# Hybrid decoder layer on 8 cores: contiguous weight runs, conditioning bias as columns, gated w_out made mid-way, first gate/up blocks in w_in's room

## What was changed

- w_ada, w_gate and w_up are laid out by the host so that each transfer reads one contiguous run per partition: 4096 f32 of w_ada (before, 8 runs of 512) and 1024 f32 of a gate or up block (before, 8 runs of 128).
- b_ada is no longer loaded for the eight chunks of shift and scale. It comes as 32 columns in one small transfer and is added to the finished columns; VectorE takes the diagonal straight from the PSUM bank, one pass less per chunk. The four gate chunks keep a bias row: two are loaded at the start, two behind the store of the first two gates.
- gate1 * w_out is made after "ada" 11, in the middle of the walk, in pieces of 128 rows: SyncE loads a piece, GpSimd multiplies it and SyncE stores it as bf16 to DRAM. At the walk's end one transfer brings all of it back (before, all eight loads and multiplications stood there).
- The room of w_in gets the first 22 gate/up blocks in place of w_down; the other 22 blocks and w_down follow when the walk is over.

```diff
-    wada_d = dram_in("w_ada", [D, 6 * D])
-    bada_d = dram_in("b_ada_b", [128, 6 * D])
+    wada_d = dram_in("w_ada", [12, 128, 4096])
+    bcol_d = dram_in("b_cols", [128, 32])
+    bgate_d = dram_in("b_gate_b", [128, 2 * D])
...
-    wg_d = dram_in("w_gate", [D, DFF])
-    wu_d = dram_in("w_up", [D, DFF])
+    wg_d = dram_in("w_gate", [NFC, 128, D])
+    wu_d = dram_in("w_up", [NFC, 128, D])
...
+        fgate = oT[:, 0:2048].bitcast(F32)
+        wst = [oT[:, 2048 + 2048 * i:4096 + 2048 * i].bitcast(F32) for i in range(2)]
+        wsb = [oT[:, 6144 + 1024 * i:7168 + 1024 * i] for i in range(2)]
...
-        spots = [rest0 + 512 * i for i in range(n_rest)] + [swa0 + 512 * i for i in range(n_swa)] + [xh0 + 512 * i for i in range(2)]
+        spots = [win0 + 512 * i for i in range(NFC)] + [rest0 + 512 * i for i in range(n_rest)] + [swa0 + 512 * i for i in range(n_swa)] + [xh0 + 512 * i for i in range(2)]
...
+        wd = [area(a, 512).bitcast(BF16) for a in spots[2 * NFC:3 * NFC]]
...
         def sync_program(e):
...
-            for s in [("ada", 2), ("ada", 3)] + steps:
+            for i in range(2):
+                e.dma_start(out=ba[i][:, :], in_=bgate_d[:, i * 512:(i + 1) * 512]).then_inc(l_ba[i], 16)
+            fold = -1
+            for s in steps:
                 if s[0] == "ada":
-                    b, j = plan[("ada", s[1] - 2)]
-                    e.wait_ge(free_[b], j + 1)
-                    e.dma_start(out=ba[s[1] % 2][:, :], in_=bada_d[:, s[1] * 512:(s[1] + 1) * 512]).then_inc(l_ba[s[1] % 2], 16)
...
+                    if s[1] == 11:
+                        fold = 0
                 elif s[0] == "nx" and s[1] + 2 < NTILE:
                     load_x(s[1] + 2)
+                    if 0 <= fold <= 4:
+                        if fold == 0:
...
+                            e.dma_start(out=fgate, in_=gates_d[:, 0:1024]).then_inc(l_gate[0], 16)
+                            for kc in range(2):
+                                e.dma_start(out=wst[kc], in_=wout_v[:, kc, :]).then_inc(l_wst[kc], 16)
+                        else:
+                            for kc in (2 * fold - 2, 2 * fold - 1):
+                                e.wait_ge(s_wob, kc + 1)
+                                e.dma_start(out=wob_d[:, kc * D:(kc + 1) * D], in_=wsb[kc % 2]).then_inc(st_wob[kc % 2], 16)
+                                if kc + 2 < 8:
+                                    e.dma_start(out=wst[kc % 2], in_=wout_v[:, kc + 2, :]).then_inc(l_wst[kc % 2], 16)
+                        fold += 1
...
-            for kc in range(8):
-                e.wait_ge(s_wob, max(0, kc - 1))
-                e.dma_start(out=wst[kc % 2], in_=wout_v[:, kc, :]).then_inc(l_wst[kc % 2], 16)
+            e.dma_start(out=wob3[:, :, :], in_=wob_d.rearrange("p (k c) -> p k c", k=8)).then_inc(l_wob, 16)
+            e.dma_start(out=gate_row, in_=gates_d[:, 1024:2048]).then_inc(l_gate[1], 16)
...
         def pool_program(e):
...
+            e.wait_ge(l_gate[0], 16)
+            for kc in range(8):
+                e.wait_ge(l_wst[kc % 2], 16 * (kc // 2 + 1))
+                if kc >= 2:
+                    e.wait_ge(st_wob[kc % 2], 16 * (kc // 2))
+                e.tensor_tensor(out=wsb[kc % 2], in0=wst[kc % 2], in1=fgate, op=ALU.mult).then_inc(s_wob, 1)
...
-            for fc in range(NFC):
-                e.dma_start(out=wd3[:, fc, :], in_=wd_v[:, fc, :]).then_inc(l_wd, 16)
-            e.wait_ge(l_gate[0], 16)
-            for kc in range(8):
-                e.wait_ge(l_wst[kc % 2], 16 * (kc // 2 + 1))
-                e.tensor_tensor(out=wob3[:, kc, :], in0=wst[kc % 2], in1=gate_row, op=ALU.mult).then_inc(s_wob, 1)
+            e.wait_ge(l_wob, 16)
+            for i in range(NFC):
+                load_block(i)
             b, j = plan[("oT", 31)]
             e.wait_ge(free_[b], j + 1)
-            for i in range(2 * NFC):
-                if i == n_first:
+            for i in range(NFC, 2 * NFC):
+                load_block(i)
+            for fc in range(NFC):
+                if fc == n_first:
...
+                e.dma_start(out=wd[fc], in_=wd_v[:, fc, :]).then_inc(l_wd, 16)
...
         def dve_program(e):
...
                 else:
-                    e.wait_ge(st_gate, 16 * gates_out[0])
                     vi = {0: 0, 1: 1, 3: 2, 4: 3}[vec]
-                    tt(modc[:, :], pt[:, :], ba[ci % 2][:, :], ALU.add).then_inc(freed, 1)
-                    tt(v3(dtmp[:, :], 4), v3(modc[:, :], 4), b3(identb[:, :], 128, 4, 128, 1), ALU.mult)._wait_ge(free_[b], j + 1).then_inc(s_dtmp, 1)
+                    if cols_done[0]:
+                        e.wait_ge(s_colv, cols_done[0])
+                    tt(v3(dtmp[:, :], 4), v3(pt[:, :], 4), b3(identb[:, :], 128, 4, 128, 1), ALU.mult).then_inc(freed, 1)
...
+            tt(colv[:, 0:16], colv[:, 0:16], bcol[:, 0:16], ALU.add).then_inc(s_colb, 1)
```

More of the change, by code:

```diff
@@ L260, in build_program @@
     y = nc.dram_tensor("y", [T_HALF, D], F32, kind="ExternalOutput").ap()
+    wob_d = nc.dram_tensor("w_out_gated", [128, 8 * D], BF16).ap()
     x1_d = nc.dram_tensor("x1_rows", [T_HALF, D], F32).ap()
@@ L318, in build_program @@
         colv = alloc(top, [128, 32])
+        bcol = alloc(top, [128, 32])
         a1 = alloc(top, [128, 8])
@@ L335, in build_program @@
         modc, dtmp = tail[2], tail[3]
-        wada_v = wada_d.rearrange("(k p) n -> p k n", p=128)
+        fgate = oT[:, 0:2048].bitcast(F32)
+        wst = [oT[:, 2048 + 2048 * i:4096 + 2048 * i].bitcast(F32) for i in range(2)]
+        wsb = [oT[:, 6144 + 1024 * i:7168 + 1024 * i] for i in range(2)]
         sA = ExitStack()
@@ L412, in build_program @@
         area = lambda a, n: arena_state["ar"][:, a:a + n]
-        wd3 = area(win0, 11264).bitcast(BF16).rearrange("p (k c) -> p k c", k=NFC)
         wob3 = area(early0, 4096).bitcast(BF16).rearrange("p (k c) -> p k c", k=8)
-        wst = [area(early0 + 4096 + 1024 * i, 1024) for i in range(2)]
         actT3 = area(early0, 5632).bitcast(BF16).rearrange("p (k t) -> p k t", k=NFC)
@@ L423, in build_program @@
         n_swa = (rest0 - swa0) // 512
-        spots = [rest0 + 512 * i for i in range(n_rest)] + [swa0 + 512 * i for i in range(n_swa)] + [xh0 + 512 * i for i in range(2)]
-        assert len(spots) >= 2 * NFC, len(spots)
+        assert early0 - win0 >= 512 * NFC
+        spots = [win0 + 512 * i for i in range(NFC)] + [rest0 + 512 * i for i in range(n_rest)] + [swa0 + 512 * i for i in range(n_swa)] + [xh0 + 512 * i for i in range(2)]
+        assert len(spots) >= 3 * NFC, len(spots)
         blocks = [area(a, 512).bitcast(BF16).rearrange("p (k c) -> p k c", k=8) for a in spots[:2 * NFC]]
-        n_first = min(n_rest, 2 * NFC)
-        wg_v = wg_d.rearrange("(k p) n -> p k n", p=128)
-        wu_v = wu_d.rearrange("(k p) n -> p k n", p=128)
+        wd = [area(a, 512).bitcast(BF16) for a in spots[2 * NFC:3 * NFC]]
+        n_first = min(n_rest - NFC, NFC)
         wd_v = wd_d.rearrange("(k p) n -> p k n", p=128)
         wout_v = wout_d.rearrange("(k p) n -> p k n", p=128)
-        l_cf, l_cb, l_const, l_cfm, l_constA, l_abias, l_wkv, l_wrest = [
-            sem("loaded_" + n) for n in ("cf", "cb", "const", "cfm", "constA", "abias", "wkv", "wrest")]
+        l_cf, l_cb, l_const, l_cfm, l_constA, l_abias, l_wkv, l_wrest, l_wob = [
+            sem("loaded_" + n) for n in ("cf", "cb", "const", "cfm", "constA", "abias", "wkv", "wrest", "wob")]
         l_wa = [sem("loaded_wa%d" % i) for i in range(3)]
@@ L446, in build_program @@
         st_gate = sem("stored_gates")
+        st_wob = [sem("stored_wob%d" % i) for i in range(2)]
         l_gate = [sem("loaded_gate%d" % i) for i in range(2)]
-        s_cact, s_cactB, s_dtmp, s_colv, s_a, s_exps, s_prep, s_kw, s_init, s_dg = [
-            sem(n) for n in ("cact", "cactB", "dtmp", "colv", "a12", "expsink", "negA", "kw", "init", "dg")]
+        s_colb = sem("colv_biased")
+        s_cact, s_cactB, s_colv, s_a, s_exps, s_prep, s_kw, s_init, s_dg = [
+            sem(n) for n in ("cact", "cactB", "colv", "a12", "expsink", "negA", "kw", "init", "dg")]
         s_nsq, s_nr, s_xh, s_halo, s_pq, s_sq = [sem(n) for n in ("nsq", "nr", "xh", "halo", "qhalo", "squares")]
@@ L484, in sync_program @@
             e.dma_start(out=cf[:], in_=cf_d).then_inc(l_cf, 16)
-            for dst, src in ((flag, flag_d), (n1w, n1w_d), (n2w, n2w_d), (gnw, gnw_d)):
+            for dst, src in ((flag, flag_d), (n1w, n1w_d), (n2w, n2w_d), (gnw, gnw_d), (bcol, bcol_d)):
                 e.dma_start(out=dst[:], in_=src).then_inc(l_const, 16)
-            for ci in range(2):
-                e.dma_start(out=ba[ci][:, :], in_=bada_d[:, ci * 512:(ci + 1) * 512]).then_inc(l_ba[ci], 16)
             for dst, src in ((convw, convw_d), (negA, alog_d), (dtb, dtb_d), (qnw, qnw_d), (knw, knw_d), (esink, sinks_d)):
@@ L510, in sync_program @@
                         e.dma_start(out=gates_d[:, g0:g0 + 512], in_=modc[:, :]).then_inc(st_gate, 16)
```

(58 more changed lines are left out.)

## The program it belongs to

```python
mod = (silu(c) @ w_ada + b_ada)[:, None, :]
shift1, scale1, gate1, shift2, scale2, gate2 = jnp.split(mod, 6, axis=-1)
h = rms_norm(x, norm1_w) * (1.0 + scale1) + shift1
proj = h @ w_in                       # 1024 x 2832
# ... DeltaNet heads and sliding-window heads over the sequence -> o_g, o_s ...
x = x + gate1 * (jnp.concatenate([o_g, o_s], axis=-1) @ w_out)     # 1024 x 1024
h2 = rms_norm(x, norm2_w) * (1.0 + scale2) + shift2
x = x + gate2 * ((silu(h2 @ w_gate) * (h2 @ w_up)) @ w_down)       # 1024 x 2816, twice; 2816 x 1024
```

## Where the time went without the edit

| what | value |
|---|---|
| median of three runs | 1494.83 us |
| the profiled execution | 1490.3 us |
| its span, slowest core | 1488.8 us |
| TensorE busy | 1312.5 us, 88% |
| VectorE busy | 753.0 us, 51% |
| GpSimd busy | 99.9 us, 7% |
| HBM read | 115.03 MB |

### Its profile

One profiled execution on the slowest core, in us unless ns is written; L12 is line 12 of the kernel. 1 busy time (PEld: TensorE's weight loads), 2 busy tenths in 40 slices (PEclk: granted clock), 3 DMA queues, 4 the chain that ended last, 5 costly groups with the idle time before them and its releaser, 6 DMA issues.

```text
span 1488.8 us, 46857 instructions; the slowest of 8 cores (1470.2 to 1488.8 us)
## 1 busy us (share of the span) xinstructions
PE 1312.5 (88%) x18239; PEld 822.1 (55%) x18345; DVE 753.0 (51%) x1641; ACT 605.8 (41%) x1509; POOL 99.9 (7%) x125
## 2 busy tenths in 40 slices
PE   2558889999899999999999956987999999999998
PEld 0336566667676776777767744543444444444443
DVE  4125667666665667668667676772122122222212
ACT  1335445555576675766766521463110110110110
POOL 3111000000000000000000062022410000000000
PEclk9879899999999999999999966998999999999999
DMA  9997331010000000000000096569983003003002
GB/s 162 187 168 125 74 74 42 31 31 31 31 17 17 31 17 17 17 18 31 17 3 3 17 184 159 183 174 178 129 77 110 1 0 114 1 1 113 1 1 85
DMA packets 86961, 99.50 MB, mean 67 GB/s; under 512 B 51552, under 2 KB 67168, under 8 KB 86752
## 3 DMA queue, kind: packets, MB, share of 16 engines
q0 software_dynamic: 67344, 36.37, 20.3%
q1 hardware_dynamic: 19408, 60.13, 12.5%
HBM read 115.03 MB, written 17.83 MB: 89 GB/s over the span
## 4 chain that ended last, share of the span: by engine, by line
PE 71%; DMA 11%; issue 7%; DVE 6%; ACT 3%; POOL 1%; DVEq 0%; SPq 0%; ACTq 0%; POOLq 0%
PE ps L916 16%; PE ps L684 11%; PE ps L926 10%; PE ps L701 5%; DMA arena<-w_up 4%; PE ps L772 3%; PE ps L886 3%; PE ps L786 3%; PE ps L788 3%; PE ps L741 2%; DMA arena<-w_in 2%; DMA arena<-w_gate 2%; PE ps L845 2%; DMA arena<-b_ada_b 2%; ACT arena L966 1%
## 5 line engine op out<-in xcount | busy, mean ns | idle before, releaser
L916 PE MATMUL ps<-arena 128*128 128x512 bf16 x1380 | 309.0, 382 | 11.6 <-DMA arena<-w_up 5.5
L916 PEld LDWEIGHTS ps<-arena 128*128 128x128 bf16 x1408 | 137.3, 98 | 182.5 <-issue 22.6
L684 PE MATMUL ps<-arena 128*128 128x256 bf16 x1536 | 204.8, 285 | 25.1 <-ACT arena L971 10.9
L1077 ACT ACTIVATE arena<-ps 128x512 f32<-128x512 f32 x88 | 52.5, 597 | 375.0 <-PE ps L916 375.0
L1370 DVE TENSOR_TENSOR arena<-arena,ps 128x512 bf16<-128x512 f32 x88 | 60.5, 687 | 257.1 <-PE ps L916 257.1
L684 PEld LDWEIGHTS ps<-arena 128*128 128x128 bf16 x1536 | 148.0, 102 | 53.7 <-issue 27.4
L926 PE MATMUL ps<-arena 128*128 128x512 bf16 x690 | 151.9, 379 | 0.7
L1247 DVE TENSOR_TENSOR arena<-arena,ps 128x512 bf16<-128x512 bf16 x128 | 87.4, 683 | 62.0 <-PE ps L788 61.4
L926 PEld LDWEIGHTS ps<-arena 128*128 128x128 bf16 x704 | 69.0, 98 | 83.0
L788 PE MATMUL ps<-arena 64*64 64x32 bf16 x2560 | 100.1, 182 | 5.4 <-DVE arena L1238 2.4
L971 ACT ACTIVATE arena<-ps 128x256 bf16<-128x256 f32 x160 | 60.2, 387 | 104.5 <-PE ps L684 67.7
(11 more groups left out here) (180 smaller groups left out, 1870.4 us busy)
## 6 DMA issues: line engine op xcount, KB each, us to landing
arena<-xo SPq DMA_DIRECT2D x32, 512.0 KB, 3.9
arena<-w_ada POOLq DMA_DIRECT2D x12, 1024.0 KB, 27.3
arena<-xp SPq DMA_DIRECT2D x16, 512.0 KB, 7.3
x_rows<-arena SPq DMA_DIRECT2D x16, 512.0 KB, 4.6
arena<-x_rows SPq DMA_DIRECT2D x16, 512.0 KB, 3.3
y<-arena SPq DMA_DIRECT2D x16, 512.0 KB, 2.7
arena<-w_down POOLq DMA_DIRECT2D x22, 256.0 KB, 24.1
arena<-w_gate POOLq DMA_DIRECT2D x22, 256.0 KB, 15.6
```

The source lines that it names most:

```text
L684: ins = mm(pt[:, 0:256], win3[:, kc, c0:c0 + 128], hT3[n % 2][:, kc, :], kc == 0, kc == 7)
L916: ins = e.matmul(pt[:, :], lhsT=blocks[k][:, kc, :], rhs=h2T3[:, kc, t0:t0 + 512], start=kc == 0, stop=kc == 7)
```

## Forecast, written ahead of the run

TensorE was taken to bound the middle, nearly always busy DMA engines the start and first feed-forward group. Terms 11 + 8 + 15 + 2 - 1 = 35 us gave 1460 us, range 1442 to 1479 with 8 chances in 10.

## Measured

The edit saved 0.67% of the run time.

The kernel takes 1484.43 us (median of six runs, 1480.43 to 1595.26) against 1494.37 us before (six runs). Three executions far above the others (1561.74 and 1584.16 us before, 1595.26 us after, the last with a granted clock of 0.86 to 0.88 on four of the cores) are left out of the ratio. It is 0.9933 with a 95% interval of 0.9914 to 0.9952: 0.7% faster, some 10 us, where 35 us were forecast.

What follows compares the result with a forecast made beforehand.

Steps and rivals of the forecast that it cites:

- With longer runs I expect the queue ahead of w_in to be some 8 us shorter: Kernel start: TensorE waits 32.5 us for w_ada; longer runs save some 8 us, estimated as a quarter of that wait.
- Bias transfers off the path: Kernel start: two bias transfers of 11.7 and 12.2 us leave the path, gaining TensorE's single wait of 10.9 us.
- Mid-walk gating: Middle of the walk: gating w_out there may cost VectorE and SyncE about 1 us.
- First feed-forward group: Gate and up products, 91.4 us against the second group's 76.1: early blocks and longer runs gain 15 us.
- End of the walk: Walk's end: blocks replace w_down's equal burst and w_out's gating leaves GpSimd; TensorE did not wait there, so 2 us.
- The other side: Gated w_out stores delay x loads and its late transfer holds the projection: about 1505 us; no separate chance given.

## Afterwards

### Why the prediction was wrong

The main cause: the change gained 20 of the 26 us forecast at two places and lost nearly as much, 18 us, at two others. On the mean of the eight cores' profiles, 9 us went where the bias loads left the path and 11 us in the first feed-forward group; 9 us came back because w_ada's long runs held up the small constants that VectorE needs for the start, and 9 us because gating w_out in the middle of the walk slows the walk there. What remains is 0.7% (ratio 0.9933, 0.9914 to 0.9952).

- *"With longer runs I expect the queue ahead of w_in to be some 8 us shorter."* This step failed, and with the wrong sign: the first product with w_in came 9.2 us later, 69.6 against 60.4 us. TensorE's waits on w_ada did become shorter, 24.7 against 32.5 us. But the forecast looked at w_ada's queue alone. The DMA engines give the queue of w_ada and the queue of the constants one packet each in turn, between 10 and 30 us 425 packets of one and 425 of the other. With packets of 7.3 KB and 0.72 us in place of 1 KB and 0.11 us, the last constant landed 33.7 us after its issue, where it had taken 14.5 us (each on the slowest core). VectorE stood 35.3 us for it (12.0 before) and TensorE then 25.3 us for VectorE. With w_ada alone back in short runs, the first product came at 60.3 us and the kernel took 0.9846 of the time before. With long runs and the constants ahead of them on the same queue it came at 58.2 us, and the kernel took 0.9857; so the long runs by themselves were worth some 2 us here, not 8. The Trainium skill states the rule in "DMA: Bandwidth & Descriptors", section on queues, rings and completion order: each DMA engine goes round the queues that have work, a packet at a time. The equal packet counts agree with it.
- *Bias transfers off the path, 10.9 us.* This held: from the first product with w_in to pair 1 (the second of the walk's sixteen pairs of tiles) the kernel went from 66.1 to 57.2 us. With w_ada alone back in short runs the first product came when it had come before, and pair 1 came 11.4 us earlier (115.1 against 126.5 us). The gate chunks' row buffer still has to be stored before the next one is made, so VectorE now waits 10.8 us for a store that the second bias load had hidden; TensorE stood 2.8 us behind that wait (slowest core), where it had stood 10.9 us behind the bias loads.
- *Mid-walk gating, "about 1 us".* This step failed by size: 9.0 us, from pair 3 to pair 7 (173.1 against 164.1 us). The forecast took the gating for work beside the path. With the gating alone put back to the walk's end the stretch is 163.9 us.

  What grew with the whole change are TensorE's pauses with nothing to wait for in the profile, from 1.9 to 7.0 us on the mean of the cores; its waits for VectorE did not grow (7.4 and 6.8 us). The pauses come at fixed places of its program, most of them 1 to 3 us each. On core 0 the three longest fall beside 16 KB packets of the queue that the profile calls "instruction" (at 244.4, 274.8 and 287.3 us; the pauses end at 246.5, 277.1 and 289.6 us), each of which came 8.6 to 10.3 us after the packet before it, where such packets had lain 4.6 to 7.9 us apart before the change (200 to 330 us); one more gap of 8.6 us, up to 228.1 us and at the lower clock level, has no pause. The pauses vanish when the transfers are cut to 8 columns. That it is the fetch of TensorE's instructions which comes late fits this and is not proven.

  TensorE also spent 33.3 us of the stretch at the lower of its two clock levels (1.2 and 2.4 GHz) where it had spent 21.3 us. That is not all due to the pauses: on core 0 the mean granted clock between 220 and 310 us fell from 0.95 to 0.87, but 10.2 us at the lower level lie at 221 to 231 us, ahead of the gating's first transfer at 237.4 us.

  GpSimd's multiplications are a second way. A VectorE operation on two operands in SBUF stands until the multiplication is over: with the whole change one of 0.68 us took 2.63 us, another of 0.18 us took 2.3 us. The Trainium skill says so in "SBUF — State Buffer", section on who interferes with whom: such an operation and a GpSimd one that reads SBUF exclude each other. The trace agrees. With the whole change this did not show in TensorE's waits; with the transfers cut to 8 columns the multiplications met other operations, and its waits for VectorE rose to 14.6 us. Without the multiplications the stretch took 170.6 us, without the transfers 171.9 us, and three more profiles with the gating in full took 171.5 to 172.1 us: how the 9.0 us divide between the two stays open.
- *First feed-forward group, 15 us.* The mechanism was right, the size a little off: 11.4 us, 89.5 to 78.1 us. I had the 91.4 us of the slowest core; the mean was 89.5 us, and the group still does not reach the second's 76.1 us though it waits for no block (8.7 us before, on the mean of the cores). The clock makes up the rest: on the slowest core the first 4.1 us of the group ran at a granted clock of 0.50, the lower level, and do the work of some 2 us at the upper one. The reason given was half right: with the blocks in 512-byte runs again but 22 of them loaded early, the group took 77.9 us. It was the room, not the run length.
- *End of the walk, 2 us.* From pair 7 to the first gate product 1.6 us, within what profiles differ by. Whether taking the gating away from there won anything is not shown: with it back, pair 7 to the first gate product took 626.6 us, against 624.0 us with the whole change and 623.6 to 627.5 us in five other profiles without it there.
- *The other side* (stores holding up the loads of x, the late transfer holding the projection) did not come: TensorE waited for neither.

Between the mean of the cores in the two profiles (5.1 us) and the medians of the runs (9.9 us) there is a difference; a profile is one execution, and the one after was the slowest but one of its runs.

### What to carry to other kernels

When transfers are made longer, look for the short ones that run beside them on another queue: each of their packets waits for one long packet, so what the start needs first should go ahead on the same queue. Idle time of GpSimd and of the DMA engines in the middle of a TensorE-bound stretch is not free: the transfers that feed GpSimd came with pauses of TensorE, and its multiplications can hold VectorE. Put such work where TensorE waits anyway, or measure the stretch with and without it. To stop a first pass from waiting for weights, first ask whether some of them can have room earlier; that alone did it here.

### What the runs showed of the hardware that was not expected

- Two queues in use at once moved the same number of packets, 1043 and 1042 with 1 KB on the one side, 205 and 205 with 7.3 KB: shares go by packets, not by bytes.
- Transfers of some 6 MB over 90 us, at a DMA share of 0.25, were enough for TensorE pauses of 1 to 3 us at the same two lines of the program (L814 and L816) on all eight cores.
- A run length of 128 f32 against 1024 f32 changed the median landing of a gate block only from 12.6 to 14.8 us.
